# A mixture-of-experts kernel: each expert block's down product moved next to its own gate/up product

**Profiler page.** One profiled execution on the slowest core, in us unless ns is written; L12 is line 12 of the kernel. 1 busy time (PEld: TensorE's weight loads), 2 busy tenths in 40 slices (PEclk: granted clock), 3 DMA queues, 4 the chain that ended last, 5 costly groups with the idle time before them and its releaser, 6 DMA issues.

```text
span 1114.1 us, 12721 instructions
## 1 busy us (share of the span) xinstructions
PE 1014.7 (91%) x4414; PEld 508.1 (46%) x4415; DVE 468.7 (42%) x1141; ACT 227.7 (20%) x416; POOL 233.1 (21%) x133
## 2 busy tenths in 40 slices
PE   4798877999999998999999999999998988998983
PEld 2344434777645453444444444444443443443431
DVE  0347857777447563323333233233333223222225
ACT  2123435655500211111111111111111001111101
POOL 1026667000000101212212212222122112111110
PEclk9899988999999998999999999999999899999997
DMA  9913434800200358788999999999999999999643
GB/s 370 397 76 151 161 141 156 344 2 2 104 29 26 114 205 363 277 321 313 351 383 383 345 384 368 396 379 386 372 355 369 358 357 361 352 355 341 228 115 151
DMA packets 55910, 296.37 MB, mean 266 GB/s; under 512 B 12066, under 2 KB 12322, under 8 KB 28834
## 3 DMA queue, kind: packets, MB, share of 16 engines
q1 hardware_dynamic: 40292, 259.84, 58.8%
q0 software_dynamic: 14976, 33.59, 11.9%
q10 hardware_dynamic: 576, 2.10, 0.5%
HBM read 280.79 MB, written 35.65 MB: 284 GB/s over the span
## 4 chain that ended last, share of the span: by engine, by line
PE 61%; SPq 17%; DVE 9%; DMA 8%; issue 3%; ACT 2%; DVEq 0%; POOLq 0%; ACTq 0%
PE psum L1095 15%; PE psum L1236 9%; PE psum L1101 7%; SPq L477 6%; SPq L476 5%; PE psum L1071 5%; PE psum L1254 4%; DVE stat L1389 4%; SPq L481 4%; PE psum L1000 4%; PE psum L961 3%; PE psum L1012 3%; PE psum L1024 3%; DMA ring<-in_w_up_dram 3%; PE psum L1212 3%
## 5 line engine op out<-in xcount | busy, mean ns | idle before, releaser
L1700 DVE SCALAR_TENSOR_TENSOR pmix<-psum,iw,pmix 128x256 f32<-128x256 f32 x52 | 25.1, 484 | 340.3 <-ACT pmix L850 340.3
L1095 PE MATMUL psum<-ring,lnr 128*128 128x512 f32 x352 | 154.8, 593 | 1.0 <-ACT lnr L841 1.0
L1236 PE MATMUL psum<-ring,lnr 128*64 128x512 f32 x384 | 136.2, 630 | 11.9 <-DMA ring<-in_w_up_dram 7.2
L625 POOL DMA_INDIRECT acc_rows<-xm,sidx x52 | 83.8, 1612 | 143.7 <-DVE xm L1720 66.6
L1720 DVE TENSOR_TENSOR xm<-psum,joint 128x1024 f32<-128x1024 f32 x52 | 63.7, 1224 | 99.1 <-PE psum L1101 65.3
L841 ACT ACTIVATE lnr<-psum 128x512 f32<-128x512 f32 x104 | 56.4, 595 | 223.9 <-PE psum L1212 223.9
L1095 PEld LDWEIGHTS psum<-ring,lnr 128*128 128x128 f32 x352 | 65.2, 190 | 74.8 <-issue 73.7
L578 POOL TENSOR_TENSOR joint<-ring,joint 128x4096 f32<-128x4096 f32 x8 | 72.9, 9113 | 104.9 <-ACT ring L719 104.9
L850 ACT ACTIVATE pmix<-psum 128x256 f32<-128x256 f32 x52 | 20.0, 384 | 346.7 <-PE psum L1095 208.9
L1236 PEld LDWEIGHTS psum<-ring,lnr 128*64 128x64 f32 x384 | 41.8, 144 | 69.8 <-issue 68.9
L1101 PE MATMUL psum<-kq,vr 128*128 128x512 f32 x160 | 73.4, 602 | 0.0
(11 more groups left out here) (252 smaller groups left out, 1443.6 us busy)
## 6 DMA issues: line engine op xcount, KB each, us to landing
ring<-in_w_gate_dram SPq DMA_DIRECT2D x43, 1024.0 KB, 14.0
ring<-in_w_up_dram SPq DMA_DIRECT2D x43, 1024.0 KB, 28.4
kq<-in_w_down_dram SPq DMA_DIRECT2D x31, 1024.0 KB, 29.9
ring<-in_w_down_dram SPq DMA_DIRECT2D x22, 1024.0 KB, 26.6
ring<-in_w_mod_dram SPq DMA_DIRECT2D x8, 2048.0 KB, 7.3
joint<-in_w_gate_dram SPq DMA_DIRECT2D x11, 1024.0 KB, 14.2
joint<-in_w_up_dram SPq DMA_DIRECT2D x11, 1024.0 KB, 26.0
joint<-in_w_down_dram SPq DMA_DIRECT2D x11, 1024.0 KB, 27.1
```

The source lines that it names most:

```text
L625: nc.gpsimd.indirect_dma_start(out=acc_rows[0:rows, :], out_offset=bass.IndirectOffsetOnAxis(ap=sidx[:, i % 2:i % 2 + 1], axis=0), in_=ysb ...
L1095: last = mm(PS[bank].rearrange("p (u f) -> p u f", u=2), lhs(c), w[:, :, c, :], start=(c == 0), stop=(c == DC - 1))
L1236: last = mm(PS[i % 2][r, :].rearrange("p (u f) -> p u f", u=2), x[:, P * c + HALF * h:P * c + HALF * h + HALF], w[h][:, :, c, :], start=(c ...
```

**Starting point.**

| what | value |
|---|---|
| time, median of 3 runs (lowest to highest) | 1118.22 us (1116.72 to 1118.41) |
| profiled execution, its own time | 1115.93 us |
| profiled execution, span | 1114.1 us |
| TensorE busy in the span | 1014.7 us, 91% |
| VectorE, ScalarE, GpSimd busy | 42%, 20%, 21% |
| mean granted TensorE clock | 0.968 |
| 600 to 700 us: TensorE busy, share of the DMA engines | 100.00 of 100 us, 1.00 (370 GB/s) |
| 800 to 900 us: TensorE busy, share of the DMA engines | 92.84 of 100 us, 0.99 (359 GB/s) |

**Task.**

```python
def moe_ffn(h, w_router, router_bias, w_gate, w_up, w_down, ws_gate, ws_up, ws_down):
    ...
    def expert_block(out, blk):
        tok, wr, e = blk
        rows = xpad[tok]                    # gathered rows of 1024
        y = (jax.nn.silu(rows @ w_gate[e]) * (rows @ w_up[e])) @ w_down[e]   # 1024 -> 256 -> 1024
        return out.at[tok].add((y * wr[:, None]).astype(out.dtype)), None
    routed, _ = lax.scan(expert_block, ...)
    shared = (jax.nn.silu(xt @ ws_gate) * (xt @ ws_up)) @ ws_down
    return (routed[:T] + shared).reshape(B_, L, D)
```

**Patch.** Within a round i of the block loop TensorE now does gate/up of block i, the list product of block i + 3, the row transposes of block i + 1, then the hidden transposes and the down product of the same block i. VectorE, ScalarE and GpSimd follow in that order: VectorE copies the turned hidden rows and scales the outputs of block i in round i, ScalarE takes the sigmoid of block i ahead of the row copies of block i + 1, GpSimd adds the rows of block i in round i. The functions that are called, the weight queue and the buffers stay as they were.

```diff
@@ -642,9 +642,7 @@
 
             for i in range(NB):
                 gather(i + 3)
-                if i:
-                    scatter(i - 1)
-            scatter(NB - 1)
+                scatter(i)
             pool.wait_ge(scattered, 16 * NB)
             pool.sem_inc(ov_turn, 1)
             pool.sem_inc(ov_y, 1)
@@ -843,11 +841,11 @@
             xT_copy(0)
             store_sh(NT - 1)
             for i in range(NB):
-                xT_copy(i + 1)
                 act.wait_ge(gu_mm, i + 1)
                 if i:
                     act.wait_ge(h_done, i)
                 nc.scalar.activation(sg_t, PS[i % 2][:, 0:FF], ACT.Sigmoid).then_inc(sig_done, 1)
+                xT_copy(i + 1)
 
             n_over = []
             over_count(act, n_over)
@@ -1268,21 +1266,16 @@
             row_transposes(0)
 
             for i in range(NB):
-                row_transposes(i + 1)
-                if i == 1:
-                    pe.wait_ge(ov_done, 1)
-                if i:
-                    hidden_transposes(i - 1)
                 if i == 0:
                     pe.wait_ge(sh_y, NT)
                 gate_up(i)
                 list_info(i + 3)
+                row_transposes(i + 1)
                 if i == 0:
                     over_rows()
-                if i:
-                    down(i - 1)
-            hidden_transposes(NB - 1)
-            down(NB - 1)
+                    pe.wait_ge(ov_done, 1)
+                hidden_transposes(i)
+                down(i)
 
 
             over_count(pe, n_over)
@@ -1747,22 +1740,16 @@
                 V.tensor_scalar(gidx[:, 0:1], iw[:, 0:1], 2.0 * SEQ, None, ALU.add).then_inc(ov_idx, 1)
 
             for i in range(NB):
-                if i:
-                    hidden_T(i - 1)
                 select(i + 3)
-                if i:
-                    places(i - 1)
+                places(i)
                 hidden(i)
                 if i == 0:
                     dve.wait_ge(ov_tr, 1)
                     V.tensor_copy(ovcode[0:1, 0:2 * OV].rearrange("o (a b) -> o a b", a=2),
                                   PS[6][0:1, 2 * P:4 * P].rearrange("o (a b) -> o a b", a=2)[:, :, 0:OV]).then_inc(ov_done, 1)
+                hidden_T(i)
                 indices(i + 3)
-                if i:
-                    rows_out(i - 1)
-            hidden_T(NB - 1)
-            places(NB - 1)
-            rows_out(NB - 1)
+                rows_out(i)
 
 
             over_count(dve, n_over)
```

**Forecast.** The prediction took TensorE to set the time where the change acts. New gaps of 78 us less 18 us of weight waits gave about +60 us on 1118; it forecast 1176 us, range 1156 to 1194 us.

**Effect.** Slower: a run takes 4.5% more time than it did.

The changed kernel takes 1166.89 us (median; 1166.74 to 1167.45) against 1118.06 us for the kernel before: slower by 4.5%, ratio 1.0452 with a 95% interval of 1.0427 to 1.0477. The difference of the medians is 48.8 us. The profiled execution took 1167.45 us, its span is 1165.6 us.

What follows compares the result with a forecast made beforehand.

Steps and rivals of the forecast that it cites:

- The gap per block: TensorE idle between a block's gate/up product and its down product: 1.5 us for each of 52 blocks, 78 us in all.
- The first part: From gate/up product to hidden rows: about 0.6 us TensorE idle, after list product and row transposes (1.04 us at most).
- The second part: Hidden transposes (0.38 us) and VectorE copy (0.41 us) before the down product: with hand-overs, another 0.9 us TensorE idle.
- What stands against it: TensorE's 18.5 us (14.5 + 4.0) of waits for weight loads go into the new gaps, taken off as 18 us.
- The strongest way to the other side: Loads, not TensorE, pace the whole expert stage, gaps fall inside existing waits: about 1112 us; faster by over 0.2%: 0.03.

**Why the prediction was right, and which term was off.**

**The main cause.** In the new order a block's down product needs hidden rows whose gate/up product has only just ended, and TensorE has too little other work to cover the way there: sigmoid, two VectorE products, two transposes, one copy. That makes every block 1.6 us longer, 13.3 us instead of 11.8 us, over 52 blocks. It was shown by undoing that part: with the row transposes and their copies moved as in the change, but hidden rows and down product left one block behind, the kernel took 1117.82 us against 1116.93 us for the kernel before. And it was shown from the other side: with the copy ahead of the down product done twice in the changed kernel, the time rose by 30.1 us. TensorE's waits for it grew by 23.9 us, 0.46 us a block for a copy of 0.42 us, and four blocks with a lower granted clock (0.89) took most of the rest. So nothing covers this copy.

**The gap per block.** The prediction put it at 1.5 us a block, 78 us in all, of which 0.6 us for the hidden rows and 0.9 us for transposes and copy. The total held: a block grew by 1.55 us over the 31 blocks in which no weight came late, and with half of the gate and up loads left out of both kernels, so that no load was late anywhere, the two orders took 1088.95 and 1167.48 us, 78.5 us apart. The two parts were each off, and made up for each other. In one block of each kernel, the hidden transposes start 1.76 us after the row transposes in the new order (669.02 to 670.78) and 0.87 us in the old one, 0.89 us more. The next product starts 0.95 us after the hidden transposes (670.78 to 671.73) against 0.22 us, 0.73 us more. From the timeline of the kernel before (start us, length us, operation):

```profile
877.90 1.04 PE L1212 MATMUL psum<-con,cm 128*128 128x128 f32 x8
878.77 0.38 PE L1220 MATMUL psum<-con,vr 128*128 128x128 f32 x2
878.99 1.45 PE L1095 MATMUL psum<-ring,lnr 128*128 128x512 f32 x3
```

The first part took the row transposes with their listed length of 1.04 us for work that fills the gap, but they took only 0.87 us from start to start in the old order, where the next matmuls follow at once. The second part counted as new the 0.22 us that the old order spends on the hidden transposes too. That the errors nearly cancel is luck; the mechanism, a chain that nothing covers, is what the runs showed.

The waits that the trace names are smaller than the loss: 33.3 us for the hidden rows and 26.9 us for the copy, 60.2 us together. The rest is inside TensorE's busy time: with the loads cut in both, it is 1006.8 us in the old order and 1029.7 us in the new one for the same 4414 matmuls, while some 5 us of other waits went away. VectorE's copy starts 0.47 us after the hidden transposes in both orders (670.02 to 670.49 before, 670.78 to 671.25 now). Matmuls that nothing follows show their whole length: the hidden transposes are listed with 0.44 us in the new order, where in the old one the next product began 0.22 us after their start. The Trainium skill says the same in "TensorE: Matmul & The Clock Gate", section "Step-by-step: what each phase is for": the drain of one matmul overlaps the fill of the next, and an isolated one cannot hide its own. The trace agrees, with 1.2 us of waits in a block that grew by 1.6 us.

**What stands against it.** The prediction let the late weights of the old order pay for part of the gaps, with the 18.5 us of their waits. The direction was right, and this is the mis-sized term: they were worth 28.0 us, the amount by which the kernel before got faster (1116.93 to 1088.95 us) with half of the gate and up loads left out. The prediction's sum, 1118 + 78 - 18, gives 1178 us, though it forecast 1176 us; with 28.0 us in place of 18 it gives 1168 us, and 1166.89 us were measured. Most of the difference of 9.5 us is matmuls that ran slow: without the late loads TensorE's busy time fell from 1014.7 to 1006.8 us. It shows in the timeline of the kernel before, at the longest of these waits (start us, length us, operation, in brackets the wait):

```profile
859.56 0.38 PE L1220 MATMUL psum<-con,vr 128*128 128x128 f32 x2
865.43 1.09 PE L1236 MATMUL psum<-joint,lnr 128*64 128x512 f32 x1 [5.49 <-DMA ring<-in_w_up_dram]
...
866.31 1.06 PE L1236 MATMUL psum<-joint,lnr 128*64 128x512 f32 x1
...
870.29 0.59 PE L1236 MATMUL psum<-joint,lnr 128*64 128x512 f32 x1
...
870.72 0.59 PE L1236 MATMUL psum<-joint,lnr 128*64 128x512 f32 x1
```

After the wait of 5.49 us the matmuls start 0.88 us apart (865.43, 866.31), later 0.43 us (870.29, 870.72): half the rate, so the clock is at 1.2 GHz and then at 2.4 GHz. That block took 19.1 us against 11.7 us for a usual one, 7.4 us more for a wait of 5.5 us. The Trainium skill describes this in "TensorE: Matmul & The Clock Gate", section "HAM oscillation — how this bites in real kernels": a wait for a transfer leaves the matmuls behind it at the low clock. The trace agrees: the granted clock from 840 to 940 us was 0.95 in the kernel before and is 1.00 in the same stretch of the changed one, whose short gaps (0.5 to 0.7 us) did not lower it there. So a weight wait is to be priced with the slow matmuls behind it.

**Loads as the pace.** The strongest way to the other side was that loads set the pace of the whole stage, so that the gaps would cost nothing. It holds only for the last 17 or so blocks, where the old order waited for weights: up to the 36th block the changed kernel fell behind by 53.4 us, and then the lag stopped growing. Its own time does not depend on the loads: with half of the gate and up bytes left out it took 1167.48 us against 1166.89 us.

**What to carry to other kernels.**

A software pipeline on TensorE is worth what it covers: add up the chain from one product to the next that needs it, across the other engines and with the drain of each short group of matmuls, and compare it with the work that the order leaves to run over it. A chain of about 2.7 us (from the end of the gate/up matmuls at 669.07 us to the down product at 671.73 us in one block, with 1.1 us of other matmuls over it) looks small beside a block of 11.8 us, but it is paid in every block. And a kernel in which transfers and TensorE are nearly level hides part of such a loss; take the late loads out of both orders to see its full size.

**What the runs showed that was not expected.**

A wait of 5.5 us for weights cost 7.4 us, since the first matmuls behind it ran at half rate. Gaps of 0.5 to 0.7 us twice a block left the granted clock at 1.00 from 500 to 1080 us; with the second gap at 1.0 us, four of 52 blocks ran at a lower clock (0.89 over each of them) and took 1.7 us more each.
